# Input projection: the norm of its token tiles one tile further ahead; up projection: the gate's second copy in front of the SiLU

### Which function is being tuned?

```python
a = rmsnorm(hp, g_mix[l])                      # 1040 x 1024, and 32 x 1024 for the samples
z = a @ w_in                                   # 1024 x 2752, split by columns into q, k, v, g, c_q, c_kv, k_pe
...                                            # retention, latent attention, output projection, residual add
u = rmsnorm(hp, g_ffn[l]) @ w_up               # 1024 x 5632
c = conv_b
for j in range(CONV_W):                        # causal convolution over positions, width 3
    c = c + conv_w[j] * up[:, j:j + T]         # up: u behind its two earlier rows
a, g = jnp.split(c, 2, axis=-1)
y = (jax.nn.silu(g) * a) @ w_down              # 2816 x 1024
```

### Which lines change?

In the input projection the sync engine loads x tile 3 as soon as tile 0 is scaled, in front of the three tables, and turn i loads tile i + 4; ScalarE sums and VectorE scales tile 2 ahead of the loop, VectorE ahead of its wait for the tables, and turn i sums and scales tile i + 3. In the up projection's step `second_out(n, m, 1)` stands in front of `silu(n - 1)`.

```diff
                 sp.dma_start(gq[:, :], gq_row.partition_broadcast(P)).then_inc(g_loaded, 16)
+                sp.wait_ge(norm.normed, 1)
+                load_x(sp, xt, 3, x_loaded[0])
                 for n in tabs:
                     sp.dma_start(tabs[n][:], t[n]).then_inc(tabs_loaded, 16)
                 for i in range(total):
                     g, j = divmod(i, NT)
-                    if i + 3 < NT:
-                        sp.wait_ge(norm.normed, i + 1)
-                        load_x(sp, xt, i + 3, x_loaded[i % 3])
+                    if i + 4 < NT:
+                        sp.wait_ge(norm.normed, i + 2)
+                        load_x(sp, xt, i + 4, x_loaded[(i + 4) % 3])
...
                 m.then_inc(few_out, 1)
+                sums(2)
                 for i in range(total):
                     g, j = divmod(i, NT)
-                    if i + 2 < NT:
-                        sums(i + 2)
+                    if i + 3 < NT:
+                        sums(i + 3)
...
+                norm.norm(dve, 2)
                 dve.wait_ge(g_loaded, 32)
                 dve.wait_ge(tabs_loaded, 48)
                 for i in range(total):
...
-                    if i + 2 < NT:
-                        norm.norm(dve, i + 2)
+                    if i + 3 < NT:
+                        norm.norm(dve, i + 3)
...
                 def step(n, m, q):
 
+                    second_out(n, m, 1)
                     silu(n - 1)
-                    second_out(n, m, 1)
                     few_part(n - 1, 1 - m, q)
```

### What does the profiler show before the change?

How to read it: one execution, slowest core, us unless ns; L and a number is a source line. 1 busy time by engine, 2 the same in 40 slices (tenths; PEclk the granted TensorE clock), 3 DMA queues, 4 the chain that set the end, 5 groups by cost and what they waited for, 6 DMA issues and landing times. The chain is left out here.

```text
span 1496.7 us, 26487 instructions
## 1 busy us (share of the span) xinstructions
PE 1441.8 (96%) x9549; PEld 1229.4 (82%) x9549; DVE 779.1 (52%) x1427; ACT 601.4 (40%) x1337; POOL 392.1 (26%) x520
## 2 busy tenths in 40 slices
PE   6999999999999999989999999999999999999997
PEld 5997777766876767768879999999999999787786
DVE  5522200053434444451268666665666566698877
ACT  5421111121435445541245544544454444444454
POOL 1136631040013424212003444343334432000000
PEclk9999999997999999999999999999999999999999
DMA  7421223150524424233322133323322335844764
GB/s 253 152 96 50 102 108 132 65 192 28 169 62 121 133 83 130 82 84 115 109 96 88 61 107 113 109 73 112 112 70 84 112 113 197 297 161 167 259 225 169
DMA packets 143359, 186.82 MB, mean 125 GB/s; under 512 B 22947, under 2 KB 89812, under 8 KB 143078
## 3 DMA queue, kind: packets, MB, share of 16 engines
q1 hardware_dynamic: 138462, 175.72, 36.1%
q0 software_dynamic: 4800, 9.84, 2.2%
HBM read 149.25 MB, written 36.19 MB: 124 GB/s over the span
## 5 line engine op out<-in xcount | busy, mean ns | idle before, releaser
L2988 PE MATMUL p_ff<-s_ff_th,s_ff_rhi 128*128 128x266 f32 x640 | 183.0, 286 | 0.6 <-ACT s_ff_u L2571 0.6
L2990 PE MATMUL p_ff<-s_ff_tl,s_ff_rhi 128*128 128x266 f32 x640 | 183.1, 286 | 0.0
L2991 PE MATMUL p_ff<-s_ff_th,s_ff_rlo 128*128 128x266 f32 x640 | 183.0, 286 | 0.0
L2988 PE MATMUL p_ff<-s_xh,s_ff_rhi 128*128 128x266 f32 x608 | 175.7, 289 | 6.0 <-DVE s_ff_rlo L2759 2.7
L2990 PE MATMUL p_ff<-s_xl,s_ff_rhi 128*128 128x266 f32 x608 | 174.1, 286 | 0.0
L2991 PE MATMUL p_ff<-s_xh,s_ff_rlo 128*128 128x266 f32 x608 | 173.9, 286 | 0.0
L118 PE MATMUL p_ip<-s_ip_hi,s_xh 128*128 128x512 f32 (+2 forms) x400 | 149.2, 373 | 1.4 <-DVE s_xl L216 1.4
L120 PE MATMUL p_ip<-s_ip_hi,s_xl 128*128 128x512 f32 (+2 forms) x400 | 148.2, 371 | 0.0
L119 PE MATMUL p_ip<-s_ip_lo,s_xh 128*128 128x512 f32 (+2 forms) x400 | 148.1, 370 | 0.0
L2988 PEld LDWEIGHTS p_ff<-s_xh,s_ff_rhi 128*128 128x128 f32 x608 | 114.9, 189 | 16.3 <-DVE s_ff_rlo L2759 8.6
L3093 PE MATMUL p_ff<-s_fd_wh,s_fd_ah 128*128 128x512 f32 x308 | 121.6, 395 | 4.5 <-DVE s_fd_wl L2867 4.5
(11 more groups left out here) (321 smaller groups left out, 3085.6 us busy)
## 6 DMA issues: line engine op xcount, KB each, us to landing
s_ff_raw<-in_w_up SPq DMA_DIRECT2D x44, 512.0 KB, 4.9
s_fd_lanes<-in_w_down SPq DMA_DIRECT2D x77, 256.0 KB, 3.4
s_fd_lanes<-a_rows SPq DMA_DIRECT2D x66, 256.0 KB, 3.5
a_rows<-s_ff_cv SPq DMA_DIRECT2D x22, 512.0 KB, 3.0
s_ff_scr<-in_w_down SPq DMA_DIRECT2D x11, 1024.0 KB, 5.8
s_pages<-in_cache_kv_latent SPq DMA_DIRECT2D x68, 128.0 KB, 2.1
s_ip_raw<-in_w_in SPq DMA_DIRECT2D x4, 2048.0 KB, 8.6
s_pages<-in_cache_kv_latent POOLq DMA_DIRECT2D x60, 128.0 KB, 2.4
```

The source lines that it names most:

```text
L2988: pe.matmul(out, rhi[:, s, ks_], hi_cols(k), start=first and k == 0, stop=False, skip_group_check=True)
L2990: pe.matmul(out, rhi[:, s, ks_], lo_cols(k), start=False, stop=False, skip_group_check=True)
L2991: mm = pe.matmul(out, rlo[:, s, ks_], hi_cols(k), start=False, stop=last and k == 3, skip_group_check=True)
```

### What were the times without the change?

| | us |
|---|---|
| median of 3 runs | 1501.57 (1499.26 to 1509.64) |
| profiled execution, its own time | 1498.33 |
| its span in the profile | 1496.7 |
| TensorE (PE) busy | 1441.8, 96% of the span |
| VectorE (DVE) busy | 779.1, 52% |
| ScalarE (ACT) busy | 601.4, 40% |
| GpSimd (POOL) busy | 392.1, 26% |

### What happened to the run time?

Faster: a run takes 0.52% less time than it did.

| | before | after |
|---|---|---|
| median of 10 runs each, us | 1504.23 (1495.47 to 1510.37) | 1495.17 (1491.82 to 1501.15) |
| ratio, 95% interval | | 0.9948 [0.9929, 0.9967] |
| profiled execution, its own time, us | 1498.33 | 1495.08 |
| its span, us | 1496.7 | 1493.4 |
| mean granted clock in it | 0.989 | 0.985 |

The kernel is 0.5% faster, 7.8 us by the ratio. The two profiled executions are only 3.3 us apart, so where the time came from is read from the stages first. The first view is that of the waits after the change: in the first two rows TensorE (PE) and ScalarE (ACT) from 14 to 62 us, in the third VectorE (DVE) from 0 to 70 us, in the last three TensorE from 775 to 1262 us. The columns are the total, the number of waits and the longest.

The account below looks back on a forecast made before the run. The prediction took TensorE to bound the kernel in both places, with only its waits to win. 4 us in the input projection and 0.5 us in the up projection, 4.5 us off 1501.57, gave 1497 us, between 1490 and 1504.

Parts of the forecast that it names:

- The first group: Input projection, first group: of TensorE's 5.6 us of waits for scaled tiles, 4 us won, as the tables arrive later.
- The groups behind keep TensorE busy, so this passes to the end: Input projection, after its first group: the 4 us won there reaches the kernel's end, as TensorE stays busy.
- The up projection: Up projection: the wait at the gate's drain goes, a similar one appears one product later; 0.5 us won of 2.6.
- My arithmetic on the drains: Up projection: gate's drain forward 1.10 us, SiLU back 0.60 us, second drain of a back by up to 0.60 us.

### Why was the prediction right in its range and wrong in its parts?

The time, 1495.17 us, lies in the range of 1490 to 1504 and near the 1497 forecast. That it lies so near is partly luck: the forecast took 4.5 us off 1501.57, the median of three runs, while ten runs of the kernel before gave 1504.23, and 7.8 us went (5.0 to 10.7 by the ratio's interval). Two gains lie behind it, one by the forecast mechanism and one for another reason.

**The first group: the step held, and came out nearer 3 us than 4.** I said that 5.6 us of TensorE's waits for scaled tiles could go, and that 4 us would be won. With the change those waits went, and 2.7 us of new ones came. The last transpose started at 50.3 us with the change and at 50.9 and 51.1 in two traces of this part alone. In the trace of the kernel before it started at 54.4, but in three more with the same input projection at 52.8, 53.2 and 53.7, so the 4.1 us of the one pair is the most that can be read; the means are 2.8 us apart. What kept the rest back was not what I named. I expected the tables to arrive later; VectorE went on behind its wait for them at 19.90 to 20.33 us with this part and at 19.48 to 20.67 without it, so no lateness shows. The wait itself fell from 4.8 to 1.6 us, for the most part since VectorE now scales tile 2 in that time. The new 2.7 us are two waits for low parts, behind ScalarE's waits for x, 6.8 us in three. The loads of the later x tiles are issued behind the stores of the turn before. With the scaling ahead and the loads left where they were, ScalarE waited 38.6 us for x and the kernel was 1.8% slower, so the earlier loads carry this part.

**"The groups behind keep TensorE busy, so this passes to the end": not shown by the times.** This part alone gave ratios of 1.0001 [0.9979, 1.0022] and 0.9990 [0.9974, 1.0007]. The mean granted clock was lower in both, 0.9832 and 0.9842 against 0.986; brought to one clock by the slope of 116 runs, 1.3 us for each 0.001, 3.6 and 2.9 us remain. In the traces of these two, TensorE was 3.5 and 3.3 us ahead of the kernel before at 290 us and 3.8 and 6.2 us behind it at 710 us, and the granted clock between was 0.95 and 0.94 in place of 0.96. So the first group does end earlier, and in these traces a lower clock behind it took that back. Whether the earlier end brings the lower clock is open: it was lower with the up projection's part alone as well (0.9844), which leaves that stretch as it was.

**The up projection: the wrong step.** I began with TensorE as the engine that bounds both places, of which only its waits can be won. Here it did not bound, though it was busy 38.6 to 40.0 us of each 40. I read the 2.6 us of waits for the gate's drain as caused by the drain's place behind the SiLU, and counted 0.5 us, as a like wait would appear at the drain of a one product later. Measured: the stage took 425.7 us with the change and 426.0 with only the gate's drain and the SiLU swapped, against 429.4 before (429.4 to 431.6 in four traces of the step as it was, the longest with a stretch at the lower clock in it), and no such wait moved, but for one of 0.2 us. The main cause of this half of the gain is GpSimd's first weight sum: before, VectorE's low part started 0.01 to 0.4 us ahead of it in most steps and stretched it from 1.29 us to 1.45 to 1.82, on a loop of weight load, sums, splits and convolution that turned slower than TensorE, 43.27 us per pair of steps. The swap delays that low part, the sum starts first and takes 1.29 us, and the pair takes TensorE's 42.66 us. So did the one pair in mid-stage of the kernel before that followed a sum that was not stretched. Two runs tell this from the drain's place. With the drain behind the SiLU as before and only the split of the first piece moved later, the pair took 42.66 us, the drain waits were gone and the kernel was as much faster (0.9976 [0.9956, 0.9997]) as with the swap alone (0.9980 [0.9960, 1.0001]). With the drain moved further back still, whose sums were not stretched either, the stage took 429.0 us against 429.4: nothing longer, in the one run of it.

My arithmetic on the drains was right. The drain of a did move back against the convolution's end, from 3.26 us behind it to 3.81. But that end itself came early enough against TensorE's products once the loop no longer lagged: the product that needs the drain started at 972.50 us, 0.27 us after it ended. What failed was to hold everything but ScalarE's order still: the wait showed that a loop outside TensorE was late, and the chain of waits of the kernel before named that loop, weight loads and GpSimd sums, not the SiLU.

The 4.1 and 3.7 us of the one pair of traces sum to the 7.8 us of the ratio, but that match is luck: the first is nearer 3 us over all traces, and in that pair the lead was lost again at a lower clock, so that the executions differ by 3.3 us. The timed halves alone, about 0.1% and 0.2%, sum to less. Brought to one clock, the halves are 2.9 to 3.6 and 4.8 us and the whole 7.2 to 9.1, so they add up within what these runs can tell; that is worked out with the slope, not measured.

### What carries over to other kernels?

A short wait that comes back in every step is often only where two loops meet: follow the chain of waits to the loop that is late, and look in it for an instruction that takes longer than its like. When an instruction moves, ask what its followers on other engines now run beside, above all VectorE and GpSimd. And before a gain of some us is looked for in the time, compare the granted clocks of the runs.

### What did the runs show of the hardware?

VectorE and GpSimd held each other up in turn, whichever began second. A low part from 971.71 to 972.40 us left a sum that had started at 972.00 ending at 973.56, 1.16 us after the low part, where a sum alone takes 1.29. A sum from 971.45 to 972.74 left a low part ending at 973.29, 0.55 us after the sum, where it takes 0.69 alone. The Trainium skill, page "SBUF — State Buffer", section "SBUF: two separate sides", says of a VectorE operation with two SBUF inputs against a GpSimd operation that reads SBUF that the one that starts first has the shared ports for the whole instruction and the other fully blocks. By that rule the trace agrees: either one ends nearly its full length after the other.

The mean granted clock of whole executions lay between 0.979 and 0.992 for kernels that differ by 0.5% in time. Over 116 runs 0.001 of it went with 1.3 us, so 0.003 is worth about 4 us, more than the gain in the input projection.
